# One GpSimd subtraction per weight quarter instead of four, in a two-block transformer kernel

## The chip, the cores and the metric

The kernel runs on one core of a Trainium2 chip. The metric is device time in microseconds (us) of one execution. Names of engines: PE is TensorE (PEld its weight loads), DVE is VectorE, ACT is ScalarE, POOL is GpSimd, and SP is SyncE, which only issues DMAs here.

## The reference

Two layers of a hybrid block and one layer of a second block, on 256 tokens of width 1024, all in float32. What matters here is that nearly everything is a product of the tokens with a large weight matrix that is read once:

```python
def hybrid_layer(x, ...):                 # twice
    z = rms_norm(x, norm1_g) @ w_in       # about 7,000 columns, cut into 17 pieces
    # mLSTM (conv, silu, gates), sparse attention (index scores, top 64), retention (rotary)
    y = (sigmoid(g_m) * (hm @ p_m) + sigmoid(g_a) * (ha @ p_a) + sigmoid(g_r) * (hr @ p_r))
    x = x + y @ w_out
    h2 = rms_norm(x, norm2_g)
    return x + (silu(h2 @ w_gate) * (h2 @ w_up)) @ w_down     # d_ff 2816

def second_block(x, ...):                 # once
    # attention, state-space mixer with a conv of 1536 channels, a mixture of 16 experts (2 per token)
```

## The kernel before

**Tiling.** A weight matrix is streamed from HBM in quarters: 128 partitions by 1024 float32 numbers, that is two k-tiles of 128 rows by 512 columns. The front (both hybrid layers and the second block up to its experts) takes 356 quarters, the experts 146 more that are prepared in the same way. For precision each quarter is split in two: `w_hi`, the quarter rounded to the fp32r type, made by ACT (`high`, L1131 to L1146), and `w_lo`, the quarter less `w_hi`, made by POOL (L1502 to L1508 for the first 354 quarters, `low`, L1510 to L1514, for the rest). PE then makes 12 matmuls of 512 columns per quarter: two token tiles, two k-tiles, and three products (`w_hi` with both halves of the activations, `w_lo` with the upper half; `product`, L514 to L543).

**Order.** Every engine has one queue, written out by hand, and semaphores between them. `raw`, `w_hi` and `w_lo` are rings of three quarters (`RING = 3`). ACT may round quarter q when PE has used quarter q - 3 (`s_used`); POOL may subtract when ACT has rounded (`s_hi`); PE waits for `s_lo` before it takes a quarter (L501). POOL does nothing else in the front.

**The other work.** Between quarters DVE does the arithmetic of the mixers, and ACT its functions. What the prediction speaks of: the conv (`conv`, L1679 to L1690, 4 instructions of L1685 and 12 of L1688 for one block of 512 channels), behind which ACT's silu waits; the gate scans and the rotation of queries and keys (`gate_rows`, L1692 to L1702, and L1738 to L1743), behind which the index scores L1708 and L1709 stand in DVE's queue, which empty the banks that PE needs; the norms over heads (`head_norm`, L1788 to L1800, with `rstd`, L1570 to L1582); and the sums of the three gated branches (`branch`, L1864 and L1866), where L1864 empties a bank that PE takes again and L1866 stands between two of them.

DVE reads and writes SBUF and PSUM (the `bank`s); POOL reads and writes SBUF alone.

Of the kernel before, what the change touches and what calls it, by code (L numbers as in the profile page):

```python
# [22 lines left out]
F32 = mybir.dt.float32  # L23
F32R = mybir.dt.float32r
ALU = mybir.AluOpType
# [10 lines left out]
QK = 2  # L36
QC = 512
RING = 3
LOW_PARTS = 4
BIG = 1e30  # L40
TAKEN = -3e38
HEADS_A = 8
# [94 lines left out]
def split_before(s):  # L137

    return FRONT_Q + s - whole_before(s)
# [39 lines left out]
def program(nc, stream, const, small_in, x_in, onehot, relb, scratch, skewed, alibi, gains, p_in, experts, route_tab, blank, xs_rows, y_rows, out, per):  # L179
    ctx = ExitStack()  # L180
    with ctx:
        def sb(name, shape, dt=F32):
            return ctx.enter_context(nc.sbuf_tensor(name, shape, dt))

        def sem(name):
            return ctx.enter_context(nc.semaphore(name))


        raw = sb("raw", [P, RING, QK * QC])
        w_hi = sb("w_hi", [P, RING, QK * QC], F32R)  # L190
        w_lo = sb("w_lo", [P, RING, QK * QC], F32R)
# [75 lines left out]
        s_lo = sem("lo_done")  # L267
# [83 lines left out]
        def slot(s):  # L351
            at = TT * GLU * 2 + (s % DEPTH) * QK * QC
            return arena[:, at:at + QK * QC]
# [1142 lines left out]
        @block.gpsimd  # L1496
        def _(pool):
            nc.gpsimd.memset(ones[:], 1.0).then_inc(s_z, 1)
            pool.wait_ge(s_z, 1)
            nc.gpsimd.tensor_scalar(zeros[:], ones[:, 0:P], 0.0, None, ALU.mult)  # L1500
            nc.gpsimd.memset(mv[:, :, :, P:P + 1], 1.0).then_inc(s_z, 1)
            with pool.Fori(0, FRONT_Q // RING) as r:  # L1502
                for i in range(RING):
                    pool.wait_ge(s_hi, r * RING + (i + 1))
                    for j in range(LOW_PARTS):
                        c = slice(j * QK * QC // LOW_PARTS, (j + 1) * QK * QC // LOW_PARTS)
                        part = nc.gpsimd.tensor_tensor(w_lo[:, i, c], raw[:, i, c], w_hi[:, i, c].bitcast(F32), ALU.subtract)  # L1507
                    part.then_inc(s_lo, 1)  # L1508

            def low(q):  # L1510
                i = q % RING
                src = raw[:, i, :] if q < FRONT_Q else slot(SPLIT_AT[q - FRONT_Q])
                pool.wait_ge(s_hi, q + 1)
                nc.gpsimd.tensor_tensor(w_lo[:, i, :], src, w_hi[:, i, :].bitcast(F32), ALU.subtract).then_inc(s_lo, 1)  # L1514

            for q in range(FRONT_Q // RING * RING, FRONT_Q):
                low(q)
            pool.wait_ge(s_blank, 16 * (ROUTED_ROWS // P))
            pool.wait_ge(s_addr, 1)
            for t in range(TT):  # L1520
                pool.wait_ge(s_norm, t + 1)
                for c in range(2):
                    nc.gpsimd.indirect_dma_start(
                        xs_rows, bass.IndirectOffsetOnAxis(ap=addr[:, c * TT + t:c * TT + t + 1], axis=0),
                        normed_rows[:, t, :], None).then_inc(s_scat, 16)
            for q in range(FRONT_Q, split_before(GATE_AT + 1)):
                low(q)
            for i in range(2):
                pool.wait_ge(s_ystore[i], 16 * ((POSITIONS + 1 - i) // 2))
            for c in range(2):  # L1530
                for t in range(TT):
                    nc.gpsimd.indirect_dma_start(
                        back[c * TT + t], None, y_rows,
                        bass.IndirectOffsetOnAxis(ap=addr[:, c * TT + t:c * TT + t + 1], axis=0)).then_inc(s_back[c * TT + t], 16)
            for q in range(split_before(GATE_AT + 1), ALL_SPLIT):
                low(q)
# [1014 lines left out]
```

## Time and profile before

| | |
|---|---|
| three runs | 1773.4, 1767.32 and 1768.98 us, median 1768.98 us |
| profiled execution | 1773.4 us (it is the first of these), span 1771.4 us |
| mean granted PE clock | 0.961 of full speed |
| busy | PE 93%, POOL 80%, ACT 45%, DVE 40% |
| POOL, 1416 parts of 256 columns (L1507) | 1063.3 us |
| POOL, 148 whole quarters of 1024 columns (L1514) | 2.39 us each (146 of them) |

The span falls into layer 1 (0 to 510 us), layer 2 (510 to 1020 us), the second block's mixers (1020 to 1340 us) and its experts with the end (1340 to 1771 us). In each layer the first 285 us are mixers, in which DVE is busy 50 to 75% of the time, and the rest is the feed-forward part, in which DVE is nearly idle. A duration of DVE or POOL in the trace holds the time in which the instruction had been started and did not get on.

### The profile page before, as it was taken

The numbers are of one execution on the slowest core, as the hardware profiler recorded it, in microseconds if no ns is written. First come the engines' busy times: TensorE is split into PE (matmuls) and PEld (weight loads), VectorE is DVE, ScalarE is ACT, GpSimd is POOL, SyncE is SP. The second block draws the span as 40 slices with busy tenths as digits, with TensorE's granted clock in tenths as the row PEclk, the third lists the DMA queues.
The fourth block names the chain that finished last, engine by engine and source line by source line (L and its number), as shares of the span: only waits on it lengthen the run. The fifth ranks groups of instructions, "written<-read, shape, count | busy, mean of one in ns | idle before, by whom it ended". The sixth has DMA issues, their size and how long they took to land.

```text
span 1771.4 us, 24042 instructions
## 1 busy us (share of the span) xinstructions
PE 1639.5 (93%) x7218; PEld 1267.2 (72%) x7218; DVE 711.6 (40%) x1363; ACT 796.6 (45%) x982; POOL 1423.5 (80%) x1579
## 2 busy tenths in 40 slices
PE   7899999999989798999999978899899999999976
PEld 5667777788867677777788767678675887666654
DVE  3595754201027667733100059175445221222225
ACT  4534444444434344534444435345323444555542
POOL 6778798799977796878999958777564778999992
PEclk9989999999989799999999989998999999999997
DMA  5543344555544343445555544655255767999980
GB/s 205 189 144 130 119 155 140 173 188 178 185 148 143 119 139 107 136 138 166 186 188 178 182 142 140 245 189 198 94 209 216 258 221 276 385 380 384 385 297 25
DMA packets 94056, 340.01 MB, mean 192 GB/s; under 512 B 10272, under 2 KB 14896, under 8 KB 93520
## 3 DMA queue, kind: packets, MB, share of 16 engines
q1 hardware_dynamic: 90656, 318.79, 52.0%
q10 hardware_dynamic: 2160, 15.90, 2.5%
q0 software_dynamic: 1152, 4.19, 0.7%
q8 instruction: 50, 0.82, 0.2%
q14 instruction: 38, 0.31, 0.1%
HBM read 326.24 MB, written 25.19 MB: 198 GB/s over the span
## 4 chain that ended last, share of the span: by engine, by line
POOL 54%; PE 23%; issue 20%; DMA 1%; DVE 1%; POOLq 1%; ACT 0%; DVEq 0%; SPq 0%; ACTq 0%
POOL w_lo L1507 52%; PE bank L1011 7%; PE bank L1039 6%; PE bank L1008 5%; PE bank L535 3%; POOL w_lo L1514 1%; PE bank L1054 1%; DVE x L2192 0%; DMA rows_by_expert<-gates,tiny 0%; POOLq L1502 0%; PE bank L1025 0%; DMA gates<-rows_by_expert 0%; PE bank L966 0%; DMA raw<-outputs_by_expert,tiny 0%; PE bank L564 0%
## 5 line engine op out<-in xcount | busy, mean ns | idle before, releaser
L1507 POOL TENSOR_TENSOR w_lo<-raw,w_hi 128x256 fp32r<-128x256 f32 x1416 | 1063.3, 788 | 243.2 <-ACT w_hi L1146 242.1
L535 PE MATMUL bank<-w_hi,hT 128*128 128x512 f32 x2240 | 742.8, 414 | 60.4 <-POOL w_lo L1507 29.5
L1146 ACT ACTIVATE w_hi<-raw 128x1024 fp32r<-128x1024 f32 x356 | 376.5, 1058 | 588.1 <-PE bank L535 411.0
L535 PEld LDWEIGHTS bank<-w_hi,hT 128*128 128x128 f32 x2240 | 429.5, 196 | 174.6 <-POOL w_lo L1507 35.5
L535 PE MATMUL bank<-w_lo,hT 128*128 128x512 f32 x1120 | 455.9, 407 | 0.0
L1514 POOL TENSOR_TENSOR w_lo<-arena,w_hi 128x1024 fp32r<-128x1024 f32 x146 | 345.4, 2393 | 58.7 <-ACT w_hi L1146 58.5
L535 PEld LDWEIGHTS bank<-w_lo,hT 128*128 128x128 f32 x1120 | 219.0, 196 | 54.3
L1146 ACT ACTIVATE w_hi<-arena 128x1024 fp32r<-128x1024 f32 x146 | 154.3, 1058 | 115.7 <-PE bank L1011 58.8
L832 PE MATMUL bank<-w_hi,mixT 128*128 128x512 f32 x352 | 110.8, 396 | 4.0 <-DVE mixT L1895 4.0
L1039 PE MATMUL bank<-w_hi,mixT 128*128 128x512 f32 x320 | 107.3, 416 | 0.2 <-POOL w_lo L1514 0.2
L535 PE MATMUL bank<-w_hi,mixT 128*128 128x512 f32 x304 | 98.2, 404 | 7.7 <-DVE xn L1861 2.0
L1887 DVE SCALAR_TENSOR_TENSOR arena<-bank,tiny,arena 128x256 f32<-128x256 f32 x44 | 21.1, 484 | 197.8 <-ACT arena L1296 179.5
L832 PEld LDWEIGHTS bank<-w_hi,mixT 128*128 128x128 f32 x352 | 65.8, 187 | 20.5 <-POOL w_lo L1507 4.5
L1011 PE MATMUL bank<-w_hi,hT 128*128 128x512 f32 x224 | 76.3, 421 | 0.1
L535 PEld LDWEIGHTS bank<-w_hi,mixT 128*128 128x128 f32 x304 | 55.6, 190 | 23.8 <-POOL w_lo L1507 3.2
L2116 DVE TENSOR_TENSOR arena<-bank,arena 128x256 f32<-128x256 f32 x36 | 15.3, 425 | 141.4 <-ACT arena L1427 141.4
L1039 PEld LDWEIGHTS bank<-w_hi,mixT 128*128 128x128 f32 x320 | 58.7, 188 | 18.6 <-issue 6.2
L832 PE MATMUL bank<-w_lo,mixT 128*128 128x512 f32 x176 | 69.4, 394 | 0.0
L1895 DVE TENSOR_TENSOR mixT<-bank,mixT 128x512 fp32r<-128x512 f32 x22 | 15.2, 691 | 126.5 <-ACT mixT L1303 126.5
L1039 PE MATMUL bank<-w_lo,mixT 128*128 128x512 f32 x160 | 63.2, 395 | 0.0
L535 PE MATMUL bank<-w_lo,mixT 128*128 128x512 f32 x152 | 60.7, 399 | 0.0
L1011 PE MATMUL bank<-w_hi,mixT 128*128 128x512 f32 x160 | 55.9, 430 | 0.0
(354 smaller groups left out, 1931.6 us busy)
## 6 DMA issues: line engine op xcount, KB each, us to landing
raw<-in_stream SPq DMA_DIRECT2D x356, 512.0 KB, 3.3
arena<-in_experts SPq DMA_DIRECT2D x192, 512.0 KB, 6.4
rows_by_expert<-in_blank ACTq DMA_DIRECT2D x18, 512.0 KB, 5.2
gates<-rows_by_expert SPq DMA_DIRECT2D x12, 512.0 KB, 5.7
outputs_by_expert<-xn SPq DMA_DIRECT2D x12, 512.0 KB, 5.6
arena<-in_stream SPq DMA_DIRECT2D x10, 512.0 KB, 6.1
gates<-rows_by_expert SPq DMA_DIRECT2D x3, 1024.0 KB, 4.9
outputs_by_expert<-xn SPq DMA_DIRECT2D x3, 1024.0 KB, 5.1
```

What stands on the lines that cost most here:

```text
L535: mm = pe.matmul(LIN[t][:, :], lhs[:, a, k0 + k, t * P:(t + 1) * P], w[:, k, :], start=(k0 + k == 0 and n == 0), stop=(k0 + k == nk - 1 an ...
L832: mm = pe.matmul(AB[2 * t + n][:, :], heT[:, a, k, t * P:(t + 1) * P], w[:, k, :], start=False, stop=True, skip_group_check=True)
L1008: mm = pe.matmul(b[:, :], lhs, w[:, k, :], start=(j == 0 and k == 0), stop=(j == 3 and k == 1))
L1011: mm = pe.matmul(b[:, :], hE[p % 2][:, a, QK * j + k, at], m[:, k, :], start=(j == 0 and k == 0 and i == 0), stop=(j == 3 and k == 1 and i ...
L1039: mm = pe.matmul(AB[2 * t + n][:, :], heT2[:, a, k, t * P:(t + 1) * P], m[:, k, :], start=(g == 0 and k == 0 and i == 0), stop=(g == 1 and ...
L1054: mm = pe.transpose(b[:, j * P:(j + 1) * P], xg[:, t, k * P:(k + 1) * P], ident)
L1146: act.activation(w_hi[:, s, :], src, ACT.Copy).then_inc(s_hi, 1)
L1507: part = nc.gpsimd.tensor_tensor(w_lo[:, i, c], raw[:, i, c], w_hi[:, i, c].bitcast(F32), ALU.subtract)
L1514: nc.gpsimd.tensor_tensor(w_lo[:, i, :], src, w_hi[:, i, :].bitcast(F32), ALU.subtract).then_inc(s_lo, 1)
L1887: i = dve.scalar_tensor_tensor(he[:, t, :], LIN[t][:, GLU:2 * GLU], scale(t) if scale else tc(X_INV, t), gbuf[:, t, :], ALU.mult, ALU.mult)
L1895: dve.tensor_tensor(heT[:, 1].rearrange("p k t -> p (k t)"), b[:, :], heT[:, 0].rearrange("p k t -> p (k t)").bitcast(F32), ALU.subtract). ...
L2116: i = dve.tensor_tensor(he[:, t, :], b[:, GLU:2 * GLU], gbuf[:, t, :], ALU.mult)
```

## The change

The loop over four parts goes: POOL subtracts a whole quarter in one instruction in the loop over the front too, and signals `s_lo` behind it, as it already did for the last two quarters of the front and for the experts.

```diff
-LOW_PARTS = 4
...
             with pool.Fori(0, FRONT_Q // RING) as r:
                 for i in range(RING):
                     pool.wait_ge(s_hi, r * RING + (i + 1))
-                    for j in range(LOW_PARTS):
-                        c = slice(j * QK * QC // LOW_PARTS, (j + 1) * QK * QC // LOW_PARTS)
-                        part = nc.gpsimd.tensor_tensor(w_lo[:, i, c], raw[:, i, c], w_hi[:, i, c].bitcast(F32), ALU.subtract)
-                    part.then_inc(s_lo, 1)
+                    nc.gpsimd.tensor_tensor(w_lo[:, i, :], raw[:, i, :], w_hi[:, i, :].bitcast(F32),
+                                            ALU.subtract).then_inc(s_lo, 1)
```

Both before and after, `s_lo` rises once per quarter, behind its last number. No other engine's queue changes. POOL's loop over the front before (each group of rows is one trip, three quarters):

```order
L1502 ISA
L1507 TENSOR_TENSOR w_lo<-raw,w_hi 128x256 x4
L1504 REGISTER_ALU
L1507 TENSOR_TENSOR w_lo<-raw,w_hi 128x256 x4
L1504 REGISTER_ALU
L1507 TENSOR_TENSOR w_lo<-raw,w_hi 128x256 x4
L1502 REGISTER_ALU
L1502 COMPARE_AND_BRANCH
L1514 TENSOR_TENSOR w_lo<-raw,w_hi 128x1024 x2
```

and now:

```order
L1501 ISA
L1504 TENSOR_TENSOR w_lo<-raw,w_hi 128x1024
L1503 REGISTER_ALU
L1504 TENSOR_TENSOR w_lo<-raw,w_hi 128x1024
L1503 REGISTER_ALU
L1504 TENSOR_TENSOR w_lo<-raw,w_hi 128x1024
L1501 REGISTER_ALU
L1501 COMPARE_AND_BRANCH
L1511 TENSOR_TENSOR w_lo<-raw,w_hi 128x1024 x2
```

Four instructions of 256 columns became one of 1024; the waits and signals stand where they stood.

## Rows read from the trace of the kernel before

**Rows 1.** The page: busy time and share of PE and POOL, the chain.

```profile
PE 1639.5 (93%) x7218; PEld 1267.2 (72%) x7218; DVE 711.6 (40%) x1363; ACT 796.6 (45%) x982; POOL 1423.5 (80%) x1579
...
POOL 54%; PE 23%; issue 20%; DMA 1%; DVE 1%; POOLq 1%; ACT 0%; DVEq 0%; SPq 0%; ACTq 0%
```

**Rows 2.** The page, costliest groups: busy us, mean ns; idle us before, releaser.

```profile
L1507 POOL TENSOR_TENSOR w_lo<-raw,w_hi 128x256 fp32r<-128x256 f32 x1416 | 1063.3, 788 | 243.2 <-ACT w_hi L1146 242.1
...
L1514 POOL TENSOR_TENSOR w_lo<-arena,w_hi 128x1024 fp32r<-128x1024 f32 x146 | 345.4, 2393 | 58.7 <-ACT w_hi L1146 58.5
```

**Rows 3.** Timeline, 449 to 462 us (feed-forward): start us, us, engine, line.

```profile
450.25 0.63 PE L535 MATMUL bank<-w_hi,hT 128*128 128x512 f32 x2
...
450.95 0.63 PE L535 MATMUL bank<-w_hi,hT 128*128 128x512 f32 x2
...
453.35 9.20 POOL L1507 TENSOR_TENSOR w_lo<-raw,w_hi 128x256 fp32r<-128x256 f32 x13 [0.33 <-ACT w_hi L1146]
...
454.65 1.06 ACT L1146 ACTIVATE w_hi<-raw 128x1024 fp32r<-128x1024 f32 x1 [1.38 <-PE bank L832]
...
457.45 1.06 ACT L1146 ACTIVATE w_hi<-raw 128x1024 fp32r<-128x1024 f32 x1 [1.73 <-PE bank L832]
```

**Rows 4.** List of waits, whole span: us in total, times, longest us.

```profile
PE bank L535 <- POOL w_lo L1507: 31.0, 13, 8.0
```

**Rows 5.** Timelines of DVE and of POOL, 1307 to 1314 and 127 to 136 us.

```profile
1308.74 2.89 DVE L1568 CUSTOM_DVE_ANT_0 xn<-x 128x512 f32<-128x512 f32 x1
...
1308.19 5.69 POOL L1514 TENSOR_TENSOR w_lo<-raw,w_hi 128x1024 fp32r<-128x1024 f32 x2
...
129.37 5.11 DVE L1746 TENSOR_SCALAR tiny<-logits 128x384 f32<-128x384 f32 x1
...
127.96 6.31 POOL L1507 TENSOR_TENSOR w_lo<-raw,w_hi 128x256 fp32r<-128x256 f32 x9
```

**Rows 6.** Lines L1688 and L1866: ns min/median/max, first and last start.

```profile
L1688 DVE SCALAR_TENSOR_TENSOR arena<-arena,small x60: 470/846/967, 58.0 to 1108.2; 128x256 f32<-128x256 f32 x60
...
L1866 DVE TENSOR_TENSOR xn<-xn,arena x20: 692/1134/1224, 238.1 to 1296.0; 128x512 f32<-128x512 f32 x20
```

**Rows 7.** Timeline, 597 to 609 us (gates, rotation): DVE, ACT, PE.

```profile
598.31 1.02 DVE L1698 TENSOR_TENSOR_SCAN logits<-ones,logits 4x256 f32<-4x256 f32 x1
...
608.24 0.47 DVE L1709 TENSOR_SCALAR logits<-bank,tiny 128x256 f32<-128x256 f32 x1
...
597.16 1.06 ACT L1146 ACTIVATE w_hi<-raw 128x1024 fp32r<-128x1024 f32 x1 [1.74 <-PE bank L535]
600.40 1.06 ACT L1146 ACTIVATE w_hi<-raw 128x1024 fp32r<-128x1024 f32 x1 [2.18 <-PE bank L535]
...
604.19 1.06 ACT L1146 ACTIVATE w_hi<-raw 128x1024 fp32r<-128x1024 f32 x1 [0.30 <-DMA raw<-in_stream]
...
608.77 0.59 PE L633 MATMUL bank<-arena 64*128 64x128 f32 x2 [3.99 <-DVE logits L1709]
```

**Rows 8.** Timeline, 676 to 714 us (norms over heads): POOL, DVE, PE.

```profile
679.75 7.58 POOL L1507 TENSOR_TENSOR w_lo<-raw,w_hi 128x256 fp32r<-128x256 f32 x8 [3.03 <-ACT w_hi L1146]
...
687.38 0.17 DVE L1577 TENSOR_TENSOR tiny<-tiny 128x8 f32<-128x8 f32 x1
...
707.69 0.66 DVE L1577 TENSOR_TENSOR tiny<-tiny 128x8 f32<-128x8 f32 x1
...
692.05 0.70 PE L569 MATMUL bank<-arena 128*128 128x256 f32 x2 [2.37 <-DVE arena L1967]
...
713.69 0.49 PE L701 MATMUL bank<-arena 128*128 128x128 f32 x2 [0.88 <-DVE logits L1974]
```

**Rows 9.** Timeline, 566 to 582 us (conv): ACT, POOL, PE.

```profile
572.90 1.06 ACT L1227 ACTIVATE arena<-arena 128x1024 f32<-128x1024 f32 x1 [6.34 <-DVE tiny L1690]
...
578.02 3.46 POOL L1507 TENSOR_TENSOR w_lo<-raw,w_hi 128x256 fp32r<-128x256 f32 x5 [9.37 <-ACT w_hi L1146]
...
580.85 1.22 PE L535 MATMUL bank<-w_hi,hT 128*128 128x512 f32 x2 [7.99 <-POOL w_lo L1507]
```

## The prediction

> **What bounds the kernel now.** I read the page first. PE is busy 93% of the span and POOL 80%, yet the chain that ended last puts 54% on POOL [rows 1]. Taken alone that says "POOL is the bound, so a shorter POOL instruction shortens the kernel". The timeline of a quiet stretch says otherwise. In the feed-forward part two groups of three matmuls start 0.70 us apart (450.25 and 450.95), so PE needs 4 x 0.70 = 2.80 us for the 12 matmuls of a quarter, and ACT's roundings, which PE releases, start exactly 2.80 us apart [rows 3]. POOL's parts run at 9.20 / 13 = 0.708 us, 2.83 us for four, in the same stretch [rows 3], and back to back they start 0.70 us apart. The two are nearly tied, which is why the chain can walk along POOL; but PE shows no wait there, and transposes give POOL the rest. In the list of waits PE's matmuls of L535 wait only 31.0 us in all for `w_lo`, in 13 waits [rows 4]. The longest, 8.0 us, comes once in each layer and is not POOL's fault: in layer 2 POOL had itself been idle 9.37 us for ACT, ACT 6.34 us for DVE's conv [rows 9]. So the front is bound by PE, with stalls in the mixers, and most stalls end in a DVE chain.
>
> **What the change does to POOL.** A whole quarter costs 2.393 us by the mean of 146, and 345.4 / 146 = 2.37 us by busy time [rows 2]. Four parts cost 2.78 to 2.83 us when nothing disturbs them [rows 3], 4 x 1063.3 / 1416 = 3.00 us over all of them [rows 2]. So 0.4 us less per undisturbed quarter, 354 x 0.43 = 152 us of POOL work. In the feed-forward parts (132 quarters) this buys nothing, since PE sets the 2.80 us. I cost it at zero there, with PE as the cover.
>
> **What it does to DVE.** DVE and POOL get in each other's way. At 1308.74 a DVE instruction of 512 columns with two inputs in SBUF (a like one, L1866, takes 0.69 us alone [rows 6]) took 2.89 us: it was started while the first of two whole-quarter subtractions ran (1308.19; the two took 5.69 us, not 2 x 2.37 = 4.74) [rows 5]. So it waited 2.2 us for a POOL instruction to end, and POOL was held back in its turn. With parts the same thing costs little: a conv step of L1688 takes 0.47 us alone and 0.846 in the median [rows 6], so 0.38 us extra; a step on 8 numbers takes 0.17 alone and 0.66 beside POOL [rows 8], 0.49 extra. An instruction with an input in PSUM does not lengthen: L1709 takes 0.47 us for 256 columns with POOL at work [rows 7], as L1688 does alone. After the change a step that meets a running subtraction can wait up to 2.2 us, but only once per quarter, since POOL has then nothing left until ACT delivers.
>
> The Trainium skill, SBUF — State Buffer, "SBUF: two separate sides", has the rule: VectorE with two SBUF inputs (or in a two-port mode) and GpSimd share one port pair, whoever starts first has it "for the whole instruction", and the other is blocked. The 2.89 us agree. Taken to the letter, POOL would block DVE for 4 x 0.70 us per quarter now and for 2.37 then, and the change would help even where DVE always has work. The row of L1688 disagrees: only 0.38 us of a part's 0.70 is lost.
>
> **The sum, by kinds of stretch.**
>
> *DVE always has work (conv, 553 to 569 us in layer 2 and its like, 1069 to 1108 us).* Four or more DVE steps fall on one quarter: blocked now 4 x (0.38 to 0.49) = 1.5 to 2.0 us per quarter, then once 2.2 us. That is 0.2 to 0.7 us more per quarter. Of the about 20 such quarters half lie ahead of a stall: +4 us in all (0 to 10).
>
> *A chain of few steps that PE waits for.* Gates and rotation: DVE works from 598.31 to 608.71 (L1709), and PE waits 3.99 us for it [rows 7]. ACT delivers roundings at 598.22, 601.46 and 605.25 [rows 7], so three whole subtractions start inside the chain. Each can hold DVE 2.2 to 2.4 us, some 6.9 together; the parts hold it now about 3 us (some 8 lengthened steps by 0.4). PE has reached the end of its work at 604.8 either way. +3.5 us (0 to 3.9), twice: +7. Norms over heads: two per layer, each with seven to eight steps of this kind (about 0.45 us extra each now, 3.2 us) and three subtractions inside; PE waits at the end of the one for 2.37 us and of the other for 0.88 [rows 8]. Less what the reduce steps hide, +3 us each (0 to 3.7), four times: +12.
>
> *Branch sums.* L1866 stands between the two bank reads L1864; PE needs the second bank 1.4 us into its next quarter. L1866 takes 0.69 alone, 1.13 in the median [rows 6]; with a wait of 2.2 us PE comes late by about 0.9 us, on average I take 0.5: ten pairs, +5 us (0 to 10).
>
> *What gets shorter.* After each stall in which the ring ran dry PE waits for rounding plus subtraction, now with 0.43 us less: about 10 such refills, -4 us. Beside the two of 8.0 us the 13 waits of PE for `w_lo` hold 15 us [rows 4]; the part of them in which a subtraction was stretched by long DVE steps shrinks, since one instruction is stretched once and not up to four times: I take -5 us in all, with 0 and -9 as ends.
>
> Sum: 4 + 7 + 12 + 5 - 4 - 5 = +19 us. The first pair of matmuls behind a long stall takes 1.22 us and not 0.63 [rows 3, 9], so longer stalls cost a little more on the clock; +1. The profiled execution took 1773.4 us (span 1771.4 and 2.0 around it), so 1793 for it; it was the slowest of three, and on the median of 1769 the forecast is 1789 us. The experts and the end stay as they are, since they use whole quarters already.
>
> **Rivals.**
>
> *A, faster: POOL is the bound after all.* For it: the chain's 54%, and the ring's small slack in the mixers. Mechanism: PE waits at `w_lo`, and each of these 13 waits plus those of the weight loads is cut by 0.43 to 1.5 us, while DVE's waits fall into slack. Price: the terms that get shorter alone, -9 us and a little clock: 1759. It decides if the three places of rows 7 and 8 move by less than 1 us each. Against it: PE waits there for DVE, by name.
>
> *B, no change.* Blocked time is conserved: DVE loses per quarter what it lost before (1.5 to 2.0 against 2.2 us), also in the sparse chains, and refills give it back. All losses at half: 14 - 9 = +5 at most: 1769 to 1774.
>
> *C, much slower: starvation.* At 129.37 a DVE step of 384 columns took 5.11 us, during nine parts that POOL ran in a row (6.31 us) [rows 5]; it got its turn only when POOL ran dry. If DVE loses the turn between two back-to-back whole quarters as well, a step can wait 4.7 us. In the places of rows 7 and 8 that adds up to 4 us each, six times, and it happens in the sums: +20 on top of the forecast: 1810. Against it: POOL at 2.37 us per quarter runs dry once in each 2.80 us, so rows of two are seldom.
>
> **Chances.** The forecast 0.60, A 0.14, B 0.12, C 0.14. A measurement of this kernel tells 0.3%, 5 us, from no change. Faster by more than that: 0.13 (A); within: 0.12; slower: 0.75. The forecast's own range, from the ends of its terms, is 1776 to 1804; to hold eight times in ten it must take in most of B and C: 1766 to 1811.
>
> **What would show it.** POOL's busy time in the front falls from 1063 us to about 354 x (2.4 to 2.6) = 850 to 920. DVE's busy time grows, and L1577 and its like show 2.2 to 2.5 us now and then; the medians of L1866 and L1688 tell how often. PE's wait before L633 grows from 3.99 to about 7.5, before L569 from 2.37 to about 5, before L701 from 0.88 to about 4. The feed-forward parts keep ACT's 2.80 us. If those three waits stand still, the forecast is wrong and A or B holds; if DVE steps above 4 us are common, C. If the feed-forward part gets shorter, PE was not its bound.

## The result and the profile after

The kernel after takes 1820.72 us (median of 4 runs, 1819.81 to 1821.38), the kernel before 1770.38 us beside it (4 runs, 1767.32 to 1773.4). The ratio is 1.0284, interval 1.0264 to 1.0304. So it is slower, as forecast, but by 50 us and not by 20, and outside the stated range that ended at 1811. The profiled execution took 1817.22 us (span 1815.3), against 1773.4 (span 1771.4) before: 43.9 us more between the two spans. Readings of traces below are of these 43.9, where nothing else is said.

The page of the kernel after, busy time, chain, and POOL's group; they answer to [rows 1] and the first of [rows 2]. Line numbers are one or three lower than before (L1504 was L1507, L1145 was L1146, L534 was L535).

```profile
PE 1654.6 (91%) x7218; PEld 1279.4 (70%) x7218; DVE 780.6 (43%) x1363; ACT 796.5 (44%) x982; POOL 1239.0 (68%) x517
...
issue 38%; POOL 32%; PE 25%; DVE 2%; DMA 1%; POOLq 1%; ACT 0%; DVEq 0%; ACTq 0%
...
L1504 POOL TENSOR_TENSOR w_lo<-raw,w_hi 128x1024 fp32r<-128x1024 f32 x354 | 879.3, 2489 | 470.6 <-ACT w_hi L1145 469.4
```

POOL saved 184 us in the front (1063.3 to 879.3). DVE grew by 69 us (711.6 to 780.6) with the same 1363 instructions. PE is busy 15.1 us longer (1639.5 to 1654.6) with the same 7218 matmuls, so it ran them at a lower clock, and 28.8 us longer idle. The three numbers are the change in short: what POOL gained nobody needed, PE waited for a part of what DVE lost, and PE's matmuls ran slower besides.

Where it happened shows in windows that end at the same piece of work in both traces: the mixers of layer 1, the feed-forward part of layer 1, the mixers and feed-forward part of layer 2, the second block up to its experts, the experts and the end. (Each limit is the start of ACT's rounding of quarter 84, 140, 228 and 284, and of the last one of the front.) Columns: window, its length, busy time and count of each engine, granted PE clock, DMA share, GB/s. Before:

```profile
0.00:334.30 334.30, 296.96 (x1364) 234.12 (x1364) 191.05 (x365) 152.19 (x184) 262.26 (x342) 0.97 0.47 155
334.30:497.90 163.60, 162.84 (x713) 131.34 (x714) 16.25 (x30) 71.87 (x85) 156.76 (x225) 0.99 0.55 183
497.90:842.90 345.00, 311.06 (x1436) 246.85 (x1435) 190.56 (x368) 156.43 (x190) 273.51 (x353) 0.95 0.42 136
842.90:1006.50 163.60, 162.83 (x713) 131.29 (x714) 16.25 (x30) 71.89 (x86) 156.76 (x225) 0.99 0.56 183
1006.50:1309.90 303.40, 272.11 (x1224) 214.63 (x1223) 157.78 (x270) 133.32 (x163) 216.73 (x283) 0.93 0.49 170
1309.90:1771.40 461.50, 433.69 (x1772) 308.98 (x1770) 139.66 (x303) 210.88 (x280) 357.43 (x156) 0.96 0.75 281
```

The same windows of the kernel after:

```profile
0.00:347.90 347.90, 299.23 (x1364) 236.89 (x1364) 216.96 (x365) 152.31 (x183) 214.21 (x91) 0.96 0.44 149
347.90:511.60 163.70, 162.88 (x713) 131.38 (x714) 16.30 (x30) 71.92 (x86) 134.18 (x57) 0.99 0.54 185
511.60:873.50 361.90, 317.90 (x1436) 253.04 (x1434) 219.75 (x368) 156.62 (x189) 223.36 (x89) 0.93 0.39 129
873.50:1037.20 163.70, 162.88 (x713) 131.35 (x714) 16.29 (x30) 71.94 (x86) 134.20 (x57) 0.99 0.54 185
1037.20:1353.70 316.50, 277.96 (x1224) 217.65 (x1223) 172.07 (x270) 132.82 (x162) 176.12 (x72) 0.91 0.47 163
1353.70:1815.30 461.60, 433.72 (x1772) 309.04 (x1770) 139.24 (x303) 210.93 (x280) 356.92 (x156) 0.96 0.75 281
```

Both feed-forward parts and the experts stand still, within 0.1 us each. The mixers of layer 1 grow by 13.6 us, those of layer 2 by 16.9, the second block by 13.1. PE's busy time grows by 2.3, 6.8 and 5.9 us there, at a granted clock of 0.96, 0.93 and 0.91 (it was 0.97, 0.95 and 0.93); the rest is idle time. DVE's busy time grows by 25.9, 29.2 and 14.3 us, more than the span each time.

Who PE waited for, whole span, kernel after (us in total, times, longest); the first row answers to [rows 4]:

```profile
PE bank L534 <- POOL w_lo L1504: 17.6, 4, 8.6
...
PE bank L534 <- ACT arena L1216: 16.4, 7, 5.3
PE bank L632 <- DVE logits L1706: 13.9, 2, 7.0
...
PE bank L534 <- DVE xn L1858: 8.9, 3, 4.8
PE bank L568 <- DVE arena L1964: 8.8, 2, 4.4
PE bank L759 <- DVE logits L1816: 7.2, 2, 3.6
...
PE bank L534 <- DVE arena L1861: 5.4, 8, 0.9
...
PE bank L700 <- DVE logits L1971: 3.7, 2, 1.9
```

Before, the same waits that moved were:

```profile
PE bank L535 <- ACT arena L1217: 9.8, 6, 4.3
PE bank L633 <- DVE logits L1709: 8.0, 2, 4.0
PE bank L569 <- DVE arena L1967: 4.7, 2, 2.4
PE bank L535 <- DVE xn L1861: 2.0, 1, 2.0
PE bank L701 <- DVE logits L1974: 1.7, 2, 0.9
PE bank L535 <- DVE arena L1864: 1.0, 2, 0.5
```

and L760 for DVE's L1819 was not among them. The wait for `w_lo` fell by 13.4 us, from 13 waits to 4, and seven others rose by 37.1 (6.6 + 5.9 + 6.9 + 4.1 + 7.2 + 4.4 + 2.0). PE stopped waiting for POOL and waited for DVE (and for ACT's silu behind DVE's conv) instead.

What such a wait is made of, at the softmax of layer 2, timelines of DVE, POOL and PE of the kernel after (start us, us, engine, line):

```profile
773.53 2.15 DVE L1863 TENSOR_TENSOR xn<-xn,arena 128x512 f32<-128x512 f32 x1
...
775.87 5.61 DVE L1816 TENSOR_TENSOR logits<-logits,tiny 128x1024 f32<-128x1024 f32 x2
...
776.39 7.31 POOL L1504 TENSOR_TENSOR w_lo<-raw,w_hi 128x1024 fp32r<-128x1024 f32 x2 [1.26 <-ACT w_hi L1145]
...
781.61 0.87 PE L759 MATMUL bank<-cst,logits 128*128 128x128 f32 x6 [3.59 <-DVE logits L1816]
```

and at the same place before:

```profile
749.57 4.22 DVE L1819 TENSOR_TENSOR logits<-logits,tiny 128x1024 f32<-128x1024 f32 x2
...
746.90 10.24 POOL L1507 TENSOR_TENSOR w_lo<-raw,w_hi 128x256 fp32r<-128x256 f32 x9
...
751.69 0.72 PE L535 MATMUL bank<-w_hi,hT 128*128 128x512 f32 x2 [1.54 <-POOL w_lo L1507]
```

Three things are to be seen here. L1863, 0.69 us alone, takes 2.15. The two L1816 (1024 and 2048 columns) take 5.61 us, not 4.22. And POOL's two whole quarters take 7.31 us and not 2 x 2.37 = 4.74: the whole instruction is stretched as well. Where PE waited 1.54 us for `w_lo`, it now waits 3.59 us for L1816.

### The profile page after: what moved, and what is told of

The parts are those of the page before. It is cut to its first block, busy times and chain, and to the rows that moved or that the text cites. A ratio compares the mean times of both kernels' runs of the same rounds, so it can differ in the third digit from the quotient of the medians.

```text
span 1815.3 us, 22980 instructions
## 1 busy us (share of the span) xinstructions
PE 1654.6 (91%) x7218; PEld 1279.4 (70%) x7218; DVE 780.6 (43%) x1363; ACT 796.5 (44%) x982; POOL 1239.0 (68%) x517
## 4 chain that ended last, share of the span: by engine, by line
issue 38%; POOL 32%; PE 25%; DVE 2%; DMA 1%; POOLq 1%; ACT 0%; DVEq 0%; ACTq 0%
POOL w_lo L1504 31%; PE bank L1010 7%; PE bank L1038 6%; PE bank L1007 5%; PE bank L534 5%; POOL w_lo L1511 1%; PE bank L1053 1%; DVE x L2189 0%; DMA rows_by_expert<-gates,tiny 0%; POOLq L1501 0%; PE bank L1024 0%; POOLq L1503 0%; DVE xn L1863 0%; PE bank L563 0%; DMA gates<-rows_by_expert 0%
## 5 line engine op out<-in xcount | busy, mean ns | idle before, releaser
L1504 POOL TENSOR_TENSOR w_lo<-raw,w_hi 128x1024 fp32r<-128x1024 f32 x354 | 879.3, 2489 | 470.6 <-ACT w_hi L1145 469.4
L534 PE MATMUL bank<-w_hi,hT 128*128 128x512 f32 x2240 | 743.7, 414 | 57.9 <-POOL w_lo L1504 17.6
L1145 ACT ACTIVATE w_hi<-raw 128x1024 fp32r<-128x1024 f32 x356 | 376.3, 1058 | 613.1 <-PE bank L534 500.4
L534 PEld LDWEIGHTS bank<-w_hi,hT 128*128 128x128 f32 x2240 | 431.7, 197 | 169.6 <-issue 36.5
L534 PE MATMUL bank<-w_lo,hT 128*128 128x512 f32 x1120 | 456.6, 408 | 0.0
L534 PEld LDWEIGHTS bank<-w_lo,hT 128*128 128x128 f32 x1120 | 219.5, 196 | 54.7
L1145 ACT ACTIVATE w_hi<-arena 128x1024 fp32r<-128x1024 f32 x146 | 154.2, 1058 | 115.7 <-PE bank L1010 58.8
L831 PE MATMUL bank<-w_hi,mixT 128*128 128x512 f32 x352 | 113.2, 403 | 4.0 <-DVE mixT L1892 4.0
L534 PE MATMUL bank<-w_hi,mixT 128*128 128x512 f32 x304 | 101.4, 415 | 16.7 <-DVE xn L1858 8.9
L1038 PE MATMUL bank<-w_hi,mixT 128*128 128x512 f32 x320 | 107.3, 416 | 0.2 <-POOL w_lo L1511 0.2
L534 PEld LDWEIGHTS bank<-w_hi,mixT 128*128 128x128 f32 x304 | 57.6, 196 | 34.4 <-DVE arena L1861 5.7
L534 PE MATMUL bank<-w_lo,mixT 128*128 128x512 f32 x152 | 61.8, 407 | 0.0
L1010 PE MATMUL bank<-w_hi,mixT 128*128 128x512 f32 x160 | 55.8, 430 | 0.0
```

Of the source, the lines that this page charges most:

```text
L534: mm = pe.matmul(LIN[t][:, :], lhs[:, a, k0 + k, t * P:(t + 1) * P], w[:, k, :], start=(k0 + k == 0 and n == 0), stop=(k0 + k == nk - 1 an ...
L831: mm = pe.matmul(AB[2 * t + n][:, :], heT[:, a, k, t * P:(t + 1) * P], w[:, k, :], start=False, stop=True, skip_group_check=True)
L1010: mm = pe.matmul(b[:, :], hE[p % 2][:, a, QK * j + k, at], m[:, k, :], start=(j == 0 and k == 0 and i == 0), stop=(j == 3 and k == 1 and i ...
L1038: mm = pe.matmul(AB[2 * t + n][:, :], heT2[:, a, k, t * P:(t + 1) * P], m[:, k, :], start=(g == 0 and k == 0 and i == 0), stop=(g == 1 and ...
L1145: act.activation(w_hi[:, s, :], src, ACT.Copy).then_inc(s_hi, 1)
L1504: nc.gpsimd.tensor_tensor(w_lo[:, i, :], raw[:, i, :], w_hi[:, i, :].bitcast(F32), ALU.subtract).then_inc(s_lo, 1)
```

## The experiments

Each kernel is the kernel before but for the loop over the front on POOL, which takes the number of parts from a list. A trip is three quarters, 118 trips in all; a layer is 48 of them, 26 for its mixers and 22 for its feed-forward part; the second block has the last 22.

```diff
-            with pool.Fori(0, FRONT_Q // RING) as r:
+            for first, stop, parts in RUNS:
+                with pool.Fori(first, stop) as r:
...
-                    for j in range(LOW_PARTS):
+                        for j in range(parts):
```

The kernel before ran beside each, with a median of 1768 to 1770 us in each set.

**1 and 2. Mixers against feed-forward.** Four parts in the mixers and the second block, whole quarters in the feed-forward parts, and the reverse:

```diff
+RUNS = [(0, 26, 4), (26, 48, 1), (48, 74, 4), (74, 96, 1), (96, 118, 4)]
```

> Four parts in the mixers (quarters 0 to 77 of each layer and all of the second block), one whole subtraction per quarter in the feed-forward parts (quarters 78 to 143 of each layer). Theory L (DVE is blocked by whole subtractions, and PE waits for DVE in the mixers): the whole loss of 50 us goes, the time is that of the kernel before within 0.3% (1770 us; at most 1 us less for two refills). Rival F (whole subtractions cost something in the feed-forward part too, by PE or by DMA): at least 10 us of the 50 stay, 1780 us or more. Rival P (POOL bounds the feed-forward part): 132 quarters get 0.4 us shorter each, down to 1720 us.

Measured 1770.29 us, ratio 1.0001 (0.9987 to 1.0014).

```diff
+RUNS = [(0, 26, 1), (26, 48, 4), (48, 74, 1), (74, 96, 4), (96, 118, 1)]
```

> The reverse: whole subtractions in the mixers, four parts in the feed-forward parts. Theory L: 1820 us as after the change, within 0.3%. Rival F: 1810 or less. Together with the run before it says whether the two parts of the program add up to the 50 us.

Measured 1817.69 us, ratio 1.0275 (1.0249 to 1.03). All of the loss comes from the mixers and the second block. In the feed-forward parts POOL's 22.6 us (156.76 to 134.18 in the windows) buy nothing.

**3 and 4. Two and eight parts, everywhere.**

```diff
+RUNS = [(0, 118, 2)]
```

> Two parts of 512 columns everywhere. A part should take 1.2 to 1.3 us, so a DVE step waits up to 1.1 us, twice per quarter. Theory L, with the wait of a single step as what counts: between the two kernels, about a third of the way, 1785 us (1775 to 1800). If only the blocked time per quarter counted (2 x 1.05 us against 4 x 0.45 and 2.2), 1810 or more.

Measured 1795.79 us, ratio 1.015 (1.0125 to 1.0175), inside the range and 10 us above the middle that I expected.

```diff
+RUNS = [(0, 118, 8)]
```

> Eight parts of 128 columns everywhere. From 0.70 us for 256 and 2.35 for 1024 columns a part should take about 0.42 us and a quarter 3.3 to 3.4 us, more than PE's 2.80. So POOL becomes the bound in the feed-forward parts (132 x 0.55 = 70 us more there) and in the mixers, although DVE's steps wait less: 1860 us or more. Were the wait of a DVE step all that counts, it would be faster than before, under 1765 us.

Measured 1916.07 us, ratio 1.0827 (1.0787 to 1.0868). POOL's group on its page, two of PE's waits, and timelines of DVE and POOL at the gates of layer 2:

```profile
L1508 POOL TENSOR_TENSOR w_lo<-raw,w_hi 128x128 fp32r<-128x128 f32 x2832 | 1248.2, 499 | 209.4 <-ACT w_hi L1146 209.3
```

```profile
PE bank L535 <- POOL w_lo L1508: 69.6, 111, 10.1
...
PE bank L633 <- DVE logits L1710: 22.1, 2, 12.1
```

```profile
674.61 12.87 DVE L1699 TENSOR_TENSOR_SCAN logits<-ones,logits 4x256 f32<-4x256 f32 x1
...
673.62 13.32 POOL L1508 TENSOR_TENSOR w_lo<-raw,w_hi 128x128 fp32r<-128x128 f32 x32
```

Eight parts cost POOL 1248.2 / 354 = 3.5 us per quarter, more than PE's 2.80. In the two feed-forward parts POOL is the bound: by the same roundings as above they take 188.1 us each and not 163.6, 49 us together. The other 100 us lie in the mixers (42 and 48) and the second block (11), and there DVE loses as well, against what I expected: the scan L1699, 0.75 us at its shortest, was kept out for 12.87 us by parts of 128 columns, and PE's wait behind it grew from 4.0 to 12.1 us. Counted over the trace, 17 DVE steps of the front are longer by more than 2.4 us each than the same steps at their shortest in the runs before, after, 4, 5 and 10; together 130 us. DVE's busy time is 779.5 us, as long as with whole quarters. One, two, four and eight parts give 1821, 1796, 1769 and 1916 us: the count before the change is the best of the four when used everywhere.

**5. Without POOL's reads.** One subtraction of 16 columns, and eight memsets of 126 columns instead of the rest. This leaves out nearly all of the lower half of the weights.

```diff
+nc.gpsimd.tensor_tensor(w_lo[:, i, 0:16], raw[:, i, 0:16], w_hi[:, i, 0:16].bitcast(F32), ALU.subtract)
+for j in range(8):
+    part = nc.gpsimd.memset(w_lo[:, i, 16 + 126 * j:142 + 126 * j].bitcast(F32), 0.0)
```

> POOL reads almost nothing: per quarter it subtracts 16 columns and clears the other 1008 of w_lo in eight pieces, so the lower half of the weights is left out of the result. Expected 1.5 to 2.3 us of POOL per quarter. Theory L (what lengthens DVE's steps is that both engines want to read SBUF): DVE's busy time falls below the 712 us of the kernel before, L1688 takes 0.47 us everywhere, and the time is 1740 to 1765 us, under the kernel before. Rival (any POOL instruction, writing alone, blocks DVE; or it is a matter of semaphores and POOL's length): DVE's steps stay lengthened, 1770 us or more.

Measured 1701.72 us, ratio 0.9621 (0.96 to 0.9642), some 38 us below the range that I expected. Its page:

```profile
PE 1619.3 (95%) x7218; PEld 1257.9 (74%) x7218; DVE 611.0 (36%) x1363; ACT 796.8 (47%) x982; POOL 869.0 (51%) x3349
```

DVE needs 611.0 us for the 1363 instructions that took 711.6 before and 780.6 after. The conv step L1689 (L1688 before) takes at most 0.49 us in all of its 60 instances, beside POOL instructions of which nearly all only write; with four parts its median was 0.846. So what lengthens DVE's steps is a POOL instruction that reads, and the rival (any POOL instruction blocks) is out. Even the kernel before loses 100 us of DVE time beside POOL, and POOL's reads, with its duration, cost 67 us of the total. This run shortens POOL to about 1.5 us per quarter as well, (96.7 + 434.6) / 354, so of the 67 us it does not say how much is each cause's.

**6, 7 and 13. Four parts at chosen places only, whole quarters elsewhere.** At the norms over heads (trips 13 to 15 of each layer), at softmax and the first branch sums (trips 16 to 19), and at both (13 to 19):

```diff
+RUNS = [(0, 13, 1), (13, 16, 4), (16, 61, 1), (61, 64, 4), (64, 118, 1)]
```

> Whole subtractions everywhere but in quarters 39 to 47 of each layer, where the norms over heads stand: four parts there. By quarter, the changed kernel lost 4.4 us in layer 1 and 5.9 in layer 2 in this stretch. Theory L with local losses: 10 us come back, 1810 us (1807 to 1813). Rival (a loss that is taken away here is taken by the next stall): less than 5 us come back, 1815 or more.

```diff
+RUNS = [(0, 16, 1), (16, 20, 4), (20, 64, 1), (64, 68, 4), (68, 118, 1)]
```

> Whole subtractions everywhere but in quarters 48 to 59 of each layer, where the normalization of the attention weights (two steps of 2.28 and 1.2 us) and one branch sum stand. I had forecast a gain of about 2 us per layer here from whole subtractions; by quarter the changed kernel lost 4.4 and 5.9 us. If these losses are this place's own, 10 us come back, 1810 us (1807 to 1813). If my forecast was right and the loss comes from elsewhere, 1820 or more.

```diff
+RUNS = [(0, 13, 1), (13, 20, 4), (20, 61, 1), (61, 68, 4), (68, 118, 1)]
```

> Four parts at trips 13 to 19 of each layer (quarters 39 to 59: norms over heads, softmax, first half of the branches), whole quarters elsewhere. My theory: the two places are separate, so their gains of 15.4 and 17 us add to 32: 1788 us (1785 to 1792). Rival (the gain of the one is partly the gain of the other, since what the norms leave late the softmax chain finds): 1795 or more.

**12. Four parts in the second block only.**

```diff
+RUNS = [(0, 96, 1), (96, 118, 4)]
```

> Four parts only in the second block's quarters (trips 96 to 117), whole quarters in both layers. My theory: the second block lost 13 us of the 44, so this gives 1820.7 - 13 = 1808 us (1804 to 1811), and PE's wait for the 7.0 us gate and 3.6 us softmax chains of the layers stands. Rival (a loss in one place is partly a shift of what the layers left in the ring, so blocks are not additive): 1814 or more.

Medians: 1805.29 (6), 1803.83 (7), 1798.16 (13) and 1802.4 us (12), ratios 1.0208, 1.021, 1.0175 and 1.0198, each with some 0.003 either way. Against 1820.7 that is 15, 17, 23 and 18 us gained. All four came out below the ranges that I expected: 6, 7 and 12 gave 2 to 3 us more back, within what executions differ. For 13 my expectation missed, and the time is the rival's (1795 or more): more than 6 or 7 gained alone, but not their sum (32 wanted, 23 had). But these are medians of four executions that differ by 7 to 12 us among themselves. The lengths of the three stretches in the profiled executions, worked out from the starts of the same ACT roundings as above, say more:

| us | mixers, layer 1 | mixers, layer 2 | second block |
|---|---|---|---|
| before | 334.3 | 345.0 | 303.4 |
| after | 347.9 | 361.9 | 316.5 |
| 6, norms | 344.7 | 355.2 | 320.0 |
| 7, softmax | 343.4 | 355.7 | 312.4 |
| 13, both | 339.4 | 351.7 | 314.2 |
| 12, second block | 348.2 | 361.9 | 302.9 |
| 9, below | 330.1 | 343.2 | 301.4 |

In the two layers, where 6, 7 and 13 differ from the kernel after, they gain 9.9, 10.7 and 18.7 us: nearly additive. The second block is the same work in those three and in the kernel after, and still takes 312.4 to 320.0 us from one profiled execution to the next, a spread as large as what is missing in the sum of the medians. Run 12 takes the second block back to 302.9 and leaves the layers as they were: its loss is separate, 13 us. The windows of runs 12, 6 and 7 over that block answer to the fifth rows of the windows above:

```profile
1037.40:1340.30 302.90, 269.66 (x1223) 212.77 (x1222) 157.40 (x270) 133.34 (x162) 216.50 (x270) 0.94 0.48 169
1027.10:1347.10 320.00, 279.16 (x1224) 218.07 (x1224) 172.44 (x270) 133.11 (x162) 176.06 (x72) 0.91 0.47 160
1026.30:1338.70 312.40, 272.17 (x1224) 213.28 (x1222) 172.77 (x270) 133.14 (x162) 177.42 (x72) 0.93 0.48 165
```

They say what the spread is. In runs 6 and 7, with whole quarters in this block, PE is idle for 40.8 and 40.2 us, but busy for 279.2 and 272.2, at a granted clock of 0.91 and 0.93: 7.0 of the 7.6 us are the clock. With four parts there it is the same: run 1 needs 265.1 us of PE time at 0.96, the kernel before 272.1 at 0.93.

Each place shows in PE's waits. Of 7:

```profile
PE bank L535 <- POOL w_lo L1508: 29.0, 11, 8.6
```

The wait of 7.2 us for L1816 is gone, those at the gates (L633, 13.9 us) and the norms (L569, 8.8) stand, and the wait for `w_lo` is back from 4 times to 11. In 6 it is L569 that falls, to 4.8 us, and L760 that stays at 7.2.

**8 and 11. The banks first.** In `branch` both reads of a bank (L1864) come ahead of both additions (L1866), once with whole quarters and once with four parts:

```diff
                     dve.tensor_tensor(tmpy[:, t, :], LIN[t][:, :], gt, ALU.mult).then_inc(s_ld, 1)
...
+                    if t == 0:
+                        return
+                    dve.wait_ge(s_ld, ld.back(0))
+                    own(dve.tensor_tensor(xn[:, 0, n * 512:(n + 1) * 512], xn[:, 0, n * 512:(n + 1) * 512], tmpy[:, 0, :], ALU.add))
+                    i = dve.tensor_tensor(y, y, tmpy[:, 1, :], ALU.add)
```

> Whole subtractions, and in the branch sums both bank reads ahead of both additions, so that no addition (L1866 of before) stands in front of a bank read. Theory: in the changed kernel ten such additions pairs delay PE by 0.9 us (what PE's waits for L1861 show at most), besides what comes after them; 6 to 10 us come back, 1811 to 1815 us. Rival (the additions only delay later DVE work, not the bank): nothing comes back, 1820 us.

Measured 1821.5 us, ratio 1.0309 (1.0283 to 1.0335): a miss. PE's waits of 8:

```profile
PE bank L760 <- DVE logits L1820: 13.1, 2, 6.6
```

The waits for the banks are no longer among them (5.4 us in 8 waits in the kernel after). By the rounding starts this brought 0.9 us per layer up to quarter 60 of it, and 4 us per layer were lost up to quarter 64, at the softmax, where the additions now stand ahead of L1820 and its wait grew from 3.6 to 6.6 us. So the order of DVE's queue moved the loss and did not remove it.

> Four parts everywhere, both bank reads of a branch sum ahead of both additions. With whole subtractions this order brought nothing: PE's waits for the bank were small, and two additions in a row met the next subtraction. With parts an addition waits 0.45 us at most: 1765 to 1770 us, no change within 0.3%. If the order of bank reads matters by itself, 1762 or less.

Measured 1768.0 us, ratio 1.0005 (0.9984 to 1.0027): no change with four parts, as expected.

**9. Eight parts at the chains.** If a DVE chain is what PE waits for, more and smaller parts should help in just those places: eight at the gates (trip 7 of each layer) and at the norms (13 to 15), four in the rest of the mixers, whole quarters in the feed-forward parts.

```diff
+RUNS = [(0, 7, 4), (7, 8, 8), (8, 13, 4), (13, 16, 8), (16, 26, 4), (26, 48, 1), (48, 55, 4), (55, 56, 8), (56, 61, 4), (61, 64, 8), (64, 74, 4), (74, 96, 1), (96, 118, 4)]
```

> Four parts as before, eight parts of 128 columns in the quarters beside which PE waits for a DVE chain (21 to 23 and 39 to 47 of each layer), whole subtractions in the feed-forward parts. If a DVE step there waits 0.25 us and not 0.45, six or seven steps per chain, six chains: 1.5 us each less, 8 us with the clock, 1760 us (1755 to 1766). If POOL's 3.3 to 3.5 us per quarter make PE wait for w_lo instead, as they did with eight parts everywhere, it is slower, 1775 or more.

Measured 1760.78 us, ratio 0.9941 (0.9923 to 0.9959): faster than both kernels, as expected. PE's waits and, at the gates of layer 2, DVE's steps:

```profile
PE bank L633 <- DVE logits L1710: 5.9, 5, 1.9
...
PE bank L569 <- DVE arena L1968: 1.0, 2, 0.5
```

```profile
593.83 0.79 DVE L1699 TENSOR_TENSOR_SCAN logits<-ones,logits 4x256 f32<-4x256 f32 x1
...
598.00 0.84 DVE L1741 TENSOR_TENSOR arena<-arena,cst 128x512 f32<-128x512 f32 x1
```

The kernel after has for the scan and for the step of 512 columns:

```profile
614.44 2.93 DVE L1695 TENSOR_TENSOR_SCAN logits<-ones,logits 4x256 f32<-4x256 f32 x1
...
622.51 2.72 DVE L1737 TENSOR_TENSOR arena<-arena,cst 128x512 f32<-128x512 f32 x1
```

The scan takes 0.79 us beside eight parts here and took 12.87 beside eight parts in run 4, so the number of columns alone does not decide how long a step stands. Against run 1 (1770.29 us), the same but for the eight parts, this is 9.5 us less; in the profiled executions 5.8 of 9.0 lie in the mixers of the layers (330.1 and 343.2 against 334.3 and 344.8), the rest where the code is the same.

**10. Five parts in the mixers and the second block** (of 204 or 205 columns), whole quarters in the feed-forward parts.

```diff
+RUNS = [(0, 26, 5), (26, 48, 1), (48, 74, 5), (74, 96, 1), (96, 118, 5)]
```

> Five parts of 204 or 205 columns in the mixers and in the second block, whole subtractions in the feed-forward parts. A part should take 0.59 us and a quarter 2.9 to 3.0 us, at the edge of PE's 2.80. DVE steps wait 0.08 us less each (some 200 of them, of which a third is on PE's path: -5 us), POOL falls behind PE by 0.15 us per quarter between stalls (+5 to +15 us). I expect 1768 to 1780 us: no gain, since four parts are about where the two costs meet.

Measured 1820.02 us, ratio 1.0279 (1.0258 to 1.03): a miss by 40 us and more, and slower where the still smaller parts of run 9, in a few quarters, were faster. Timelines of DVE and POOL, and one of PE's waits:

```profile
134.71 14.75 DVE L1747 TENSOR_SCALAR tiny<-logits 128x384 f32<-128x384 f32 x1
...
117.31 31.93 POOL L1508 TENSOR_TENSOR w_lo<-raw,w_hi 128x204 fp32r<-128x204 f32 x50 [5.80 <-ACT w_hi L1146]
```

```profile
PE bank L564 <- DVE arena L1949: 12.6, 2, 6.3
```

A DVE step stood for 14.75 us while POOL ran the last 24 of 50 parts in a row, and ended when POOL ran dry (117.31 + 31.93 = 149.24; the step ends at 149.46). In layer 2 the same line takes 15.37 us. This is the step that took 5.11 us before [rows 5]. It is not the only one: L1577, on 6 numbers per partition and 0.16 us at its shortest, stands for 15.47 us once in each layer, and six steps of this run are longer by more than 2.4 us, 72 us together. By the rounding starts 34 of the 48 us that the two layers lose fall into the five groups of four quarters beside which five of them stand. PE's wait for `w_lo` is 38.3 us against 31.0, so POOL's own pace is the smaller part. It is rival C's mechanism, starvation, only that it belongs to many short instructions and not to two long ones: here with 204 and 205 columns, in run 4 with 128. In run 4 some of the steps got their turn while POOL went on, so running dry is not the only end of it.

## Why the prediction was right in sign and wrong in size

Right: the bound. Feed-forward parts and experts kept their length, POOL's gain was worth nothing, the loss sits in chains of DVE. POOL's time in the front fell to 879.3 us (forecast 850 to 920). A step that meets a running subtraction waits up to 2.2 us: L1866, now L1863, has a median of 2.09 us and one L1574 takes 2.31, where 0.69 and 0.16 are the shortest. Rival A is out, since runs 1 and 2 show POOL's time to be free where PE sets the pace, and B by the 50 us. C's price of 1810 was nearest, but its cause was not there: counted over the trace, no DVE step of the front is lengthened by more than 2.4 us. The range was also narrower than its terms: their ends as written add up to 1757 to 1809 and not 1776 to 1804, and the measured time lies outside both.

The Trainium skill (SBUF — State Buffer, "SBUF: two separate sides") says that the engine which holds the shared ports keeps them for its whole instruction. For whole quarters the traces agree (2.93, 2.72 and 2.15 us above). For parts they do not: a part of 0.70 us costs a step about 0.4 [rows 6], one of 128 columns up to 0.3 us in run 9, and in runs 4 and 10 DVE was kept out for far longer than one instruction. In the conv of layer 2 before, at 567 us, a step of L1688 and a part start every 0.88 us; alone they start every 0.40 and 0.70, so the two overlap in part. There the measurement decides.

Place by place, between the starts of the same ACT roundings, and split into what PE was idle longer and what its matmuls took longer (us, both layers together; quarters counted in each layer):

| place | longer | PE idle | PE busy | my sum |
|---|---|---|---|---|
| start and conv, quarters 0 to 20 | 4.2 | 3.0 | 1.2 | +4, with a part of the second block |
| gates and rotation, 20 to 38 | 0.4 | 5.7 | -5.3 | +7 |
| norms over heads, 38 to 52 | 9.0 | 3.6 | 5.3 | +12 |
| softmax and the branch sum beside it, 52 to 64 | 10.3 | 5.8 | 4.5 | nothing, or a part of -5 |
| later branch sums, 64 to 84 | 6.8 | 3.4 | 3.4 | +5, with those of the second block |
| second block | 13.2 | 7.2 | 5.9 | a part of +4 and of +5 |
| feed-forward parts, experts, end | 0.0 | 0.1 | 0.0 | 0 |
| sum | 43.9 | 28.8 | 15.0 | +20, with -4 for refills and +1 for the clock |

Two steps of the prediction failed, the sign of one term and the size of another.

- *PE's waits for `w_lo`, -4 and -5: the sign.* The waits did shrink, by 13.4 us, more than the 9 that I booked. But I booked them as gain. They lay where DVE was late as well, and the wait passed to DVE: softmax (L1816, 7.2 us from nothing) and the first bank of the branches (L1858, 2.0 to 8.9). The softmax place lost 4.4 us in layer 1 and 5.9 in layer 2, and in runs 7 and 13, with four parts there, the loss between the same starts is 0.0: about 10 us that my sum had with the other sign. I had looked up L1866 there, and not the two L1819 of 1024 and 2048 columns behind it, because PE did not wait for them then. With this term my sum had 19 us of added waiting, and 28.8 were measured.
- *Clock, +1: the size.* PE's busy time grew by 15.1 us with the same matmuls, at a granted clock of 0.951 and not 0.961. I had charged the first pair behind each stall. But the windows show it lower over whole stretches. This is the largest mis-sized term: of 43.9 us a third is not waiting but slower matmuls. Between the medians it is rather more: the five executions of the kernel after were granted 0.949 to 0.952, those of the kernel before 0.961 to 0.971, and the profiled one of these has the lowest. At 0.966, their middle, its busy time would be 1639.5 x 0.961 / 0.966 = 1631 us, an estimate, and then some 23 of the 50 us are the clock.

The other terms, with what was luck in them:

- *Norms over heads, +12.* 9.0 us were measured and run 6 gives 9.9, but the nearness is in part luck. PE's added waiting is 3.6 us, where I had 12 (L569 from 2.4 to 4.4, 5 forecast; L701 from 0.9 to 1.9, 4 forecast); the other 5.3 are slower matmuls, which I had not put there.
- *Gates and rotation, +7.* The wait grew as forecast, from 3.99 to 6.96 us in each layer, but the end moved by 0.4 us in layer 1 and not at all in layer 2. In the kernel after the clock took it up: behind the longer wait the same matmuls ran faster. Quarters 36 and 37 of layer 2, in which PE is never idle, before and after:

```profile
654.87:663.38 8.51, 8.51 (x31) 6.59 (x30) 6.43 (x9) 2.11 (x3) 7.79 (x8) 0.80 0.24 76
672.55:679.54 6.99, 6.99 (x31) 5.45 (x30) 6.71 (x9) 2.12 (x3) 4.06 (x2) 1.00 0.47 151
```

  Before, PE spent a part of these two quarters at the lower of its two levels (0.80 in the mean), after none (1.00 is 2.4 GHz). Another 1.3 us fell away in the quarters of the gates themselves (33.83 to 32.51 us of PE time). In layer 1 it is 8.5 and 7.0 us, and 7.0 in every run with whole quarters at the gates. In layer 2 it changes between such runs: 7.0 in runs 6 and 12, but 8.5 in runs 2, 7, 8 and 13, in which the gates of layer 2 cost 1.9 to 2.8 us. That layer 2 of the kernel after lost nothing here is luck of that execution.
- *Second block.* It cost 13.2 us and run 12 gives all of it back. My sum held there shares of "+4 where DVE always has work" and of the branch sums. DVE's conv of 1536 channels, ACT's silu behind it (PE's wait for L1216, 9.8 to 16.4 us) and L1858 (4.81 us at 1297) were there to be read.
- *Branch sums, +5.* PE's waits for these banks grew by 4.4 us. About right as a size; run 8 shows that taking them away alone brings nothing.

Per microsecond of added idle PE lost another half (15.1 / 28.8). As a rule for one place this does not hold: at the gates the second half was negative, and in runs 6 and 7 the second block differs by 7.0 us of PE time at the same idle time. Run 7 as a whole has 26 us more idle time than the kernel before and 1640.3 us of busy time against 1639.5. Over the kernel the direction holds: without POOL's reads (run 5) PE is idle for 83 us and busy for 1619.3, before 132 and 1639.5, after 161 and 1654.6, with eight parts 235 and 1684.8.

Open: why the lower level of the clock falls on more or fewer matmuls from one execution to the next with the same code; and why some DVE steps are kept out through a dozen and more parts of 128 or 204 columns, while most steps beside the same parts get their turn after one.

## What to carry to other kernels

When GpSimd reads SBUF beside VectorE, the length of one GpSimd instruction is a setting of its own: measure a few, and per stretch, since the best count differs between places where PE waits for a chain of VectorE and places where nobody does (four parts with eight at the chains, 1761 us, against 1769 and 1821). Before you book a shorter wait as a gain, look at which engine is ready last there when it is gone, also among the instructions that nobody waits for yet. And ask of an added stall of PE what the clock does behind it: over this kernel it cost half the added waiting once more, and at one place, in one execution, it gave the whole wait back. Look for single VectorE steps of several microseconds when the parts get smaller; the mean or the median of a line does not show them.

## What the runs showed of the hardware that I had not expected

- VectorE lost 100 us of busy time to GpSimd's subtractions already before (711.6 against 611.0 us without them), and 170 us with whole quarters.
- Smaller parts are not steadily better for VectorE. Beside parts of 128 columns its steps lost up to 0.3 us each in run 9, and in run 4 seventeen of them stood for 4 to 13 us; beside 204 or 205 columns steps stood for up to 15.47 us.
- A GpSimd instruction that only writes (memset) did not lengthen VectorE's steps: 0.49 us at most, against a median of 0.846 beside one that reads.
- The cost of a GpSimd subtraction has a small fixed part. Back to back they start every 2.36 us with 1024 columns, 1.27 with 512, 0.70 with 256 and 0.42 with 128; about 0.14 us of each is fixed, as an estimate from these four.
- The same matmuls without any wait between them took 8.51 us in one execution and 6.99 in another, at a granted clock of 0.80 and of 1.00; over the second block, with the same code and the same idle time, TensorE's busy time differed by 7.0 us.
- The stretch goes both ways: two whole quarters beside two long VectorE steps took 7.31 us, against 4.74 for two undisturbed ones.
